# A new order of work for three engines in the mixer of a streaming encoder step

## Chip, cores and metric

The kernel runs on one core of a Trainium2 chip. The metric is the device time of one execution in microseconds (us), here the median of three runs. The engines are named as in the profile: PE is TensorE's matmul, PEld its weight load, DVE is VectorE, ACT is ScalarE, POOL is GpSimd and SP is SyncE, which here only issues DMAs.

## What is computed

One layer of a hybrid encoder, for 2048 new frames and 32 decode frames: a mixer (projection of the input, latent attention with rotary parts, and RWKV-7 heads with a chunked linear recurrence), then attention, a first layer norm, a two-level mixture of experts and a second layer norm. The change touches only the mixer. Cut to what matters there:

```
proj = x @ w_in                          # queries, latents, rotary key, RWKV rows
q    = rms_norm(c_q) @ w_uq ; ckv = rms_norm(c_kv)
q_pe, kpe = rotary(...)
u    = pr + mu * (previous row of pr - pr)
a, decay, g = small products of u through tanh / sigmoid / exp
kk   = k * k_k, normalized per head
S    = S * decay + (S @ -kk) (kk*a)^T + v k^T ;  y = S @ r    # 64-row chunks
rw   = (group_norm(y) + bonus) * g
```

## The kernel before

`mixer` works on 17 tiles of 128 rows. The work on a tile is split into three stages: `project` (letter a), `rwkv` (letter b) and `heads_out` (letter c). Step i of the loop, written out 19 times, runs a on tile i, b on tile i-1 and c on tile i-2, so the stages overlap between tiles. I call one such step a round; in the steady part a round begins with the first matmul of `project`.

On each engine the three stages are Python generators, cut into pieces by `yield`. `layered` goes through a string of letters, and each letter issues the next piece of that stage: `for c in order: if c in gens: next(gens[c], None)`. When the string is used up, the pieces that remain are issued, all of a first, then b, then c. So the strings `PE_ORDER`, `ACT_ORDER`, `VEC_ORDER` and `SP_ORDER` (lines 59 to 63) are the order in which each engine's queue holds its work, and an engine executes its queue in that order. GpSimd has one stage in this loop and an empty string. Waits are on semaphores that count named steps (`t.w(avec, "xT")` waits for VectorE's step of this tile, `t.w0` for that of the tile before).

The pieces that matter here:

- PE, stage a, 48 pieces. Most are half chains of a projection (`proj`, L813: four matmuls of 128x128 by 128 columns, each two records in the trace). In order: six half chains of the queries (cq), the rotary key part, four half chains of the latents (ckv), one piece that sums the rotary key and the squares (L854 to L859, waiting for ACT's `kpe_part` and DVE's `sq_sum`), 28 half chains of the RWKV rows (pr, groups 3, 1, 0, 2), four pieces `q_nope` (L879) and four `q_pe` (L887). The last of these, qp3, marks `q_pe`. The first piece waits for `xT` of this tile.
- PE, stage b, 27 pieces of 64-row matmuls: `lora`, `kk_norm` and `bonus_sum` (L900), the gram matrices (L985, L906), five levels of a triangular solve (Z L1009, U L1017), and then G0, SA0, state_add0, y0, G1, SA1, state_add1, y1 (L920 to L953). Each SA waits for ACT's copy of G (L780), each state_add for ACT's copy of SA (L783).
- DVE, stage a, nine pieces, of which the last two are `q_rope` (L1101 to L1103, which waits for PE's `q_pe`) and `xT` (L1108, four transposes of the next x tile). Stage b has 39 pieces, among them `u_low`, `u_pad` (L1127, which waits for the DMA of the masks and the initial state), `v_turned` (L1135), `log_w` (L1139); stage c has `y_centred`, `y_rs` (a reciprocal, L1247), `y_normed`, `gated`.
- ACT has nine pieces of a (squares, `kpe_part`, `rms_root`, the copies pr3, pr1, pr0, pr2, `edges`, `q_nope`), 19 of b and three of c.
- SP issues all DMAs of the mixer in `SP_ORDER`: the next x tile when `xT` is done, then the state, then the masks, `keep` and the initial state of the next tile.

Of the kernel before, what the change touches and what calls it, by code (L numbers as in the profile page):

```python
# [55 lines left out]
LEVELS = 6  # L56


PE_ORDER = ("aacaabcaaaaaaabaaabaaaaaaaaaaaaaaabababbbaabaaababbbabababab"
            "abababaababbbabbbb")  # L60
ACT_ORDER = "bbbcbbcbbbaabbbbbaacaaaabbbabbb"
VEC_ORDER = "bcbbbbbcbabbbbbcabbbbbcbbbbbbbbbbbabbabababbbbbabaab"
SP_ORDER = "bbcaabbbacaaaaab"


# [210 lines left out]
def layered(eng, count, stages, order):  # L276

    for _, _, steps, _ in stages:
        if steps is not None:
            eng.sem_inc(steps.sem, steps.per)  # L280
    deepest = max(lag for _, lag, _, _ in stages)

    def once(i):
        gens, turns = {}, []
        for letter, lag, steps, body in stages:
            if isinstance(i, int) and not 0 <= i - lag < count:
                continue
            turns.append(Turn(eng, steps, i - lag))
            gens[letter] = body(turns[-1])
        for c in order:  # L290
            if c in gens:
                next(gens[c], None)
        for g in gens.values():
            for _ in g:
                pass
        for t in turns:
            if t.own is not None:
                t.own.whole()

    for i in range(count + deepest):  # L300
        once(i)
# [89 lines left out]
def mixer(nc, io, scr):  # L391
    ahead = scr["first_of_attention"] = first_of_attention(nc)

    with ExitStack() as ctx:
# [283 lines left out]
        def _(a):  # L678
# [124 lines left out]

            layered(a, NT, (("a", 0, aact, project), ("b", 1, act, rwkv), ("c", 2, oact, heads_out)), ACT_ORDER)

        @block.tensor
        def _(pe):
# [244 lines left out]
            pe.wait_ge(w_part[4], 32)  # L1052
            layered(pe, NT, (("a", 0, aten, project), ("b", 1, ten, rwkv), ("c", 2, oten, heads_out)), PE_ORDER)

        @block.vector
        def _(v):
# [198 lines left out]

            layered(v, NT, (("a", 0, avec, project), ("b", 1, vec, rwkv), ("c", 2, ovec, heads_out)), VEC_ORDER)

# [1350 lines left out]
```

How the kernel before makes its waits and increments, by code:

```python
    def _wait(self, counts, name, turn):  # L198
        v = self.known.get((counts.sem.name, name, turn))
        if v is None:
            v = counts.done(self.i + turn, name) if name else counts.done(self.i + turn)
        self.eng.wait_ge(counts.sem, v)
# [1 line left out]
    def do(self, ins, name):  # L204
        self.own.mark(ins, name)
        self.eng.wait_ge(self.own.sem, self.own.done(self.i, name))
# [314 lines left out]
        @block.sync  # L522
# [11 lines left out]
                consts.go(sp.dma_start(w_wa[hs], io["w_wa"][hs, 512 * r:512 * r + 512]))  # L534
                consts.go(sp.dma_start(cst[hs], io["cst"].rearrange("p (a n) -> p a n", a=7)[hs, :, hs]))
                consts.go(sp.dma_start(one64[hs], io["ident"][hs, hs]))
                consts.go(sp.dma_start(levs[hs], io["levs"].rearrange("p (a n) -> p a n", a=LEVELS)
                                      [hs, 0:LEVELS - 1, 32 * r:32 * r + 32]))
            consts.go(sp.dma_start(w_g[:], io["w_g"]))
            for k in (1, 0, 2):
                c0, c1 = w_cols[k]
                sp.dma_start(w_in[:, :, c0:c1], w_src[:, :, c0:c1]).then_inc(w_part[k], 16)
            sp.dma_start(w_uq[:], io["w_uq"].rearrange("p (a n) -> p a n", a=CQ)).then_inc(w_queries, 16)
            sp.wait_ge(first_x, 2)
            def x_load(tile):
# [91 lines left out]
            for d in (mla_out, rwkv_out, edge_out, state_out):  # L639
                sp.wait_ge(d.sem, d.done(NT - 1))
            sp.wait_ge(x_in.sem, x_in.done(NT + 1))
# [805 lines left out]
        @block.scalar  # L1447
        def _(a):
            a.wait_ge(setup, 6)
            def turn(t):
```

## Time and profile before

| | us |
|---|---|
| median of three runs | 3215.45 (3214.1 to 3217.09) |
| the profiled execution's own time | 3219.8 |
| its span, first to last instruction | 3217.8 |
| steady rounds of the mixer, 2 to 16 (15 rounds) | 142.8 to 1312.6 |
| last round of `rwkv`, without `project` | 1312.6 to 1386.6 |

The span is cut into instructions per engine; a gap on an engine is listed with what ended it. Matmul ends are modelled, so start-to-start times on PE are safer than idle times there. The granted clock of PE is 1.00 at 2.4 GHz and 0.50 at 1.2 GHz.

### The profile page before, as it was taken

The page shows a single profiled execution, that of the slowest core. Times are in us where ns is not written, and L with a number is a line of the kernel's source. Part 1 is how long each engine was busy: PE and PEld are TensorE (multiplying, and loading weights), DVE is VectorE, ACT ScalarE, POOL GpSimd, SP SyncE. Part 2 cuts the span into 40 slices and gives each one's busy share as a digit, 9 for nine tenths or more (in the row PEclk, how much of TensorE's full clock was granted, in tenths as well). Part 3 has the DMA queues.
Part 4 walks back from the last instruction along what each step waited for, and adds up shares of the span by engine and source line. Part 5 has one row for each costly group of instructions (what it writes and reads, how often), then busy time and mean ns, then how long its engine had stood idle before and what let it go on. Part 6 is the DMA issues. An engine that isn't in the chain of part 4 may idle for free. (4 is left out here: it accounts for less than half of the span.)

```text
span 3217.8 us, 65907 instructions
## 1 busy us (share of the span) xinstructions
PE 2905.5 (90%) x26600; PEld 2216.2 (69%) x26600; DVE 1740.2 (54%) x3821; ACT 970.5 (30%) x2497; POOL 529.4 (16%) x554
## 2 busy tenths in 40 slices
PE   6999999999999999669999898989976999999990
PEld 6888888888888888545555555545544777777770
DVE  1666666666666666648686877822235222222225
ACT  2333333333333333234343434412220111111115
POOL 0000010000000000000000000001112545555540
PEclk9999999999999999779999999999987999999995
DMA  6121111111121211420101010034325999896447
GB/s 195 34 39 37 37 37 37 38 37 38 37 39 37 39 37 37 100 87 2 39 1 36 4 31 6 1 116 131 127 93 203 289 331 336 268 286 174 101 92 248
DMA packets 337224, 310.21 MB, mean 96 GB/s; under 512 B 235200, under 2 KB 290528, under 8 KB 322528
## 3 DMA queue, kind: packets, MB, share of 16 engines
q1 hardware_dynamic: 315424, 238.88, 24.2%
q0 software_dynamic: 21504, 67.13, 9.1%
q8 instruction: 217, 3.56, 0.5%
q14 instruction: 79, 0.65, 0.1%
HBM read 208.12 MB, written 84.42 MB: 91 GB/s over the span
## 5 line engine op out<-in xcount | busy, mean ns | idle before, releaser
L813 PEld LDWEIGHTS mx_bank<-mx_xT,mx_w_in 128*128 128x128 f32 x5168 | 606.7, 195 | 83.9 <-issue 60.5
L813 PE MATMUL mx_bank<-mx_xT,mx_w_in 128*128 128x128 f32 x5168 | 647.9, 283 | 18.0 <-DVEq L280 14.5
L2310 DVE STREAM_TRANSPOSE ex_xT<-ex_x 128x256 f32<-128x256 f32 x256 | 141.6, 611 | 329.6 <-DMA ex_x<-scr_hx,ex_idx 329.6
L1496 PE MATMUL at_bank<-pl_kT,pl_qT 128*128 128x512 f32 (+5 forms) x656 | 289.9, 528 | 2.3 <-issue 2.3
L1468 ACT ACTIVATE at_PQ<-at_bank,at_nms 128x512 f32<-128x512 f32 (+5 forms) x328 | 192.7, 595 | 253.6 <-DVE at_nms L1596 252.1
L2158 POOL DMA_INDIRECT ex_x<-scr_hx,ex_idx x256 | 244.9, 957 | 114.9 <-issue 76.5
L2241 PE MATMUL ex_gate<-pl_wg,ex_xT 128*128 x1024 | 234.2, 382 | 13.7 <-DVE ex_xT L2310 11.5
L2241 PEld LDWEIGHTS ex_gate<-pl_wg,ex_xT 128*128 128x128 f32 x1024 | 195.8, 192 | 68.7 <-issue 45.0
L2265 PE MATMUL ex_down<-pl_wd,ex_hT 128*128 x512 | 230.3, 593 | 1.5 <-ACT ex_hT L2193 1.5
L2241 PE MATMUL ex_up<-pl_wu,ex_xT 128*128 x1024 | 231.6, 380 | 0.0
L1527 PEld LDWEIGHTS at_bank<-at_PT,at_vals 128*64 128x64 f32 (+1 forms) x2208 | 117.7, 137 | 151.6 <-issue 78.1
L1639 DVE COPY at_PT<-at_bank 128x512 f32<-128x512 f32 (+3 forms) x328 | 196.4, 600 | 45.1 <-PE at_bank L1508 27.5
L2241 PEld LDWEIGHTS ex_up<-pl_wu,ex_xT 128*128 128x128 f32 x1024 | 190.4, 191 | 22.9
L1508 PE MATMUL at_bank<-pl_at_ident,at_PQ 128*128 128x128 f32 x1104 | 184.9, 283 | 22.8 <-ACT at_PQ L1468 13.4
L2201 ACT ACTIVATE ex_y<-ex_down,kept_onehot 128x512 f32<-128x512 f32 x128 | 81.0, 684 | 410.6 <-PE ex_down L2265 410.6
L1508 PEld LDWEIGHTS at_bank<-pl_at_ident,at_PQ 128*128 128x128 f32 x1104 | 126.4, 141 | 107.5 <-issue 44.8
L1592 DVE TENSOR_REDUCE at_mx<-at_bank 128x1 f32<-128x512 f32 (+5 forms) x328 | 188.5, 575 | 15.8 <-PE at_bank L1496 10.5
L709 ACT ACTIVATE mx_pr<-mx_bank 128x256 f32<-128x256 f32 (+1 forms) x68 | 37.0, 544 | 509.0 <-PE mx_bank L813 499.6
L1527 PE MATMUL at_bank<-at_PT,at_vals 128*64 128x128 f32 (+1 forms) x2208 | 166.1, 283 | 26.2 <-DVE at_o_sb L1614 26.2
L664 POOL TENSOR_TENSOR mx_AR<-mx_u,mx_ep 128x512 f32<-128x512 f32 x17 | 20.0, 1175 | 964.1 <-DVE mx_kh L1153 964.1
L2265 PEld LDWEIGHTS ex_down<-pl_wd,ex_hT 128*128 128x128 f32 x512 | 97.4, 190 | 96.6 <-issue 93.4
L2169 POOL DMA_INDIRECT scr_acc<-ex_y,kept_tokens x64 | 103.3, 1615 | 271.8 <-ACT ex_y L2201 130.9
(310 smaller groups left out, 4506.5 us busy)
## 6 DMA issues: line engine op xcount, KB each, us to landing
pl_wg<-in_w_eg SPq DMA_DIRECT2D x32, 1024.0 KB, 6.0
pl_wu<-in_w_eu SPq DMA_DIRECT2D x32, 1024.0 KB, 8.9
pl_wd<-in_w_ed SPq DMA_DIRECT2D x32, 1024.0 KB, 13.7
mx_x<-in_x SPq DMA_DIRECT2D x76, 128.0 KB, 3.8
pl_ro_x<-in_x SPq DMA_DIRECT2D x17, 512.0 KB, 4.1
scr_hx<-ro_h SPq DMA_DIRECT2D x17, 512.0 KB, 2.6
scr_acc<-ro_ha SPq DMA_DIRECT2D x17, 512.0 KB, 3.1
co_r<-scr_acc SPq DMA_DIRECT2D x17, 512.0 KB, 5.7
```

The source lines that it names most:

```text
L813: ins = pe.matmul(dst, w_in[:, k, col:col + n], xT[:, k, :], start=(k == 0), stop=(k == KC - 1))
L1468: ins = a.activation(PQ[:, n % NP, 0:full], b[:, 0:full], ACT.Exp, bias=bias, scale=SCALE, accum_out=sums[:, j, h, 1 + gi:2 + gi])
L1496: t.mark(pe.matmul(bank[n % SB][:, 0:wd], qT[h][keys(h), j * P:(j + 1) * P], kT[h][keys(h), k0 * P:k0 * P + wd], start=True, stop=True), f ...
L1508: ins = pe.transpose(bank[SB + n % TB][0:rows, c:c + P], PQ[:, n % NP, c:c + rows], ident[:, :])
L1527: ins = pe.matmul(bank[7][64 * h:64 * h + 64, 0:P], vals[0:rows, k0 + s, 64 * h:64 * h + 64], PT[0:rows, m % NPT, s, :], start=(gi == 0 an ...
L1592: t.do(v.tensor_reduce(mx[:, 1 + gi:2 + gi], b[:, 0:wd], AX.X, ALU.max), f"max{n}")
L1639: ins = v.tensor_copy(PT[:, n % NPT, 0:full, :], b[:, 0:full * P].rearrange("p (a n) -> p a n", a=full))
L2158: x_in[s].go(g.indirect_dma_start(x[s][:, k, :], None, rows, bass.IndirectOffsetOnAxis(ap=idx[:, at:at + 1], axis=0)))
L2169: y_add[s].go(g.indirect_dma_start(scr["acc"], bass.IndirectOffsetOnAxis(ap=tokens[:, at:at + 1], axis=0), y[s][:], None, compute_op=ALU.add))
L2241: ins = pe.matmul(b[s][:, 0:FE], xT[s][:, k, :], wv[:, k * FE:(k + 1) * FE], start=(k == 0), stop=(k == KC - 1))
L2265: ins = pe.matmul(down_b[n][:, :], hT[s][:, m, :], wv[:, m * D + n * 512:m * D + (n + 1) * 512], start=(m == 0), stop=(m == FC - 1))
L2310: ins = v.transpose(xT[s][:, :, 32 * h:32 * h + 32], x[s][:, h, :].rearrange("p (i k) -> p k i", k=KC))
```

## The change

```diff
-PE_ORDER = ("aacaabcaaaaaaabaaabaaaaaaaaaaaaaaabababbbaabaaababbbabababab"
-            "abababaababbbabbbb")
-ACT_ORDER = "bbbcbbcbbbaabbbbbaacaaaabbbabbb"
-VEC_ORDER = "bcbbbbbcbabbbbbcabbbbbcbbbbbbbbbbbabbabababbbbbabaab"
+PE_ORDER = ("acaaabacaaabaaabaaaaaaaaaaaaaaaabbbbaabaabaaababbbababababab"
+            "aaabaabaababbbbbbb")
+ACT_ORDER = "bbbcbbbcbabbabbababcaaaabbabbbb"
+VEC_ORDER = "cbbbbbbbbcabbbbcbbabbbbcbbbbbbbbbababababbabbbbbbaab"
+SP_ORDER = "bcbbaabaabaacaab"
 SP_ORDER = "bbcaabbbacaaaaab"
```

No instruction is added or removed. Written out as pieces (a stage's own order never changes):

```
PE, start      before: cq0 cq0' y_mean cq1 cq1' lora_wa y_var cq2 cq2' kpe ckv0 ckv0' ckv1 ckv1' lora_g
                       SUMS pr3 pr3' kk_norm ...
               after:  cq0 y_mean cq0' cq1 cq1' lora_wa cq2 y_var cq2' kpe ckv0 lora_g ckv0' ckv1 ckv1' kk_norm
                       SUMS pr3 pr3' ...
PE, middle     before: pr0_2 bonus_sum pr0_2' gram_l pr0_3 gram_b0 gram_b1 gram_k0 pr0_3' pr2_0 gram_k1
               after:  pr0_1 bonus_sum gram_l gram_b0 gram_b1 pr0_1' pr0_2 gram_k0 pr0_2' pr0_3 gram_k1
PE, end        before: Z5 qn3 U5 qp0 qp1 SA0 qp2 state_add0 y0 G1 qp3 SA1 state_add1 y1
               after:  qn3 Z5 qp0 qp1 U5 qp2 SA0 state_add0 y0 G1 SA1 state_add1 y1 | qp3
ACT            w_tanh before y_root; cq_sq before kh_gain; kk_sq before ckv_sq and kpe_part;
               rms_root before kk_root; pr3 before g_out; q_nope before G1
DVE            y_centred before u_low; v_turned and log_w before y_rs (all before sq_sum);
               pr_edge after kk_normed; k_hat before gated; rms, cq_normed, ckv_normed, kpe
               and ckv_turned each one or two steps of the solve earlier
```

A ' marks the second half of a chain; SUMS is the piece of L854 to L859. The bar before qp3 marks the end of the string: the new `PE_ORDER` has 47 letters a for 48 pieces. `SP_ORDER` is assigned twice, and the second line is the old one.

## Rows read from the trace of the kernel before

**Rows 1.** The page, part 1: busy us, share of the span, instructions

```profile
PE 2905.5 (90%) x26600; PEld 2216.2 (69%) x26600; DVE 1740.2 (54%) x3821; ACT 970.5 (30%) x2497; POOL 529.4 (16%) x554
```

**Rows 2.** Windows: us, PE PEld DVE ACT POOL busy, clock, DMA share, GB/s

```profile
142.80:1312.60 1169.80, 1128.42 (x16294) 1013.77 (x16292) 752.32 (x1367) 387.27 (x902) 84.44 (x60) 0.99 0.20 38
924.30:1000.70 76.40, 74.31 (x1090) 66.79 (x1086) 49.98 (x92) 25.77 (x60) 5.63 (x4) 1.00 0.20 38
843.60:924.30 80.70, 77.06 (x1090) 68.93 (x1086) 49.96 (x92) 25.77 (x60) 5.63 (x4) 0.96 0.20 38
```

**Rows 3.** Waits of PE in 142.8 to 1312.6: us, times, longest

```profile
PE mx_bank L854 <- ACT mx_kp L700: 21.9, 15, 1.5
PE mx_bank L858 <- DVE mx_sq L1069: 11.4, 12, 2.3
PE mx_bank L939 <- ACT mx_SA L783: 7.2, 15, 0.5
```

**Rows 4.** Timeline, start of the loop's second round (start us, us, engine, line)

```profile
66.89 0.42 DVE L1101 TENSOR_TENSOR mx_qp<-mx_bank,mx_rope 128x256 f32<-128x256 f32 x1 [15.35 <-PE mx_bank L887]
...
68.27 1.98 DVE L1108 STREAM_TRANSPOSE mx_xT<-mx_x 128x256 f32<-128x256 f32 x4
...
70.30 3.65 PEld L813 LDWEIGHTS mx_bank<-mx_xT,mx_w_in 128*128 128x128 f32 x32 [3.64 <-DVE mx_xT L1108]
```

**Rows 5.** Timeline of DVE at the start of the round at 924.30

```profile
932.42 0.17 DVE L1127 TENSOR_TENSOR mx_u<-mx_u,mx_masks 128x4 f32<-128x4 f32 x1 [3.15 <-DMA mx_s_init<-in_s_init]
...
935.84 3.35 DVE L1247 RECIPROCAL mx_yq<-mx_yq 128x512 f32<-128x512 f32 x1
...
940.68 0.69 DVE L1139 SCALAR_TENSOR_TENSOR mx_lw<-mx_lw,mx_masks 128x512 f32<-128x512 f32 x1
```

**Rows 6.** Timeline of PE in that round, the sums and `kk_norm`

```profile
940.12 0.43 PE L854 MATMUL mx_bank<-mx_kp,mx_sel 128*64 128x128 f32 x2 [1.46 <-ACT mx_kp L700]
...
943.13 1.08 PE L900 MATMUL mx_bank<-mx_t,mx_cst 64*64 64x512 f32 x4
944.13 2.05 PE L813 MATMUL mx_bank<-mx_xT,mx_w_in 128*128 128x128 f32 x16
```

**Rows 7.** Timeline of ACT in that round: the square that `kk_norm` waits for

```profile
939.97 0.62 ACT L762 ACTIVATE mx_t<-mx_kk 128x512 f32<-128x512 f32 x1
```

**Rows 8.** DMAs of the initial state: issue in that round; landing over 15 rounds

```profile
930.01 0.43 SPq L611 DMA_DIRECT2D mx_s_init<-in_s_init  x1
...
DMA to landing us min/median/max: 2.2/2.7/4.5
```

**Rows 9.** Timeline of PE in that round, changes between stages a and b

```profile
967.76 2.95 PE L813 MATMUL mx_bank<-mx_xT,mx_w_in 128*128 128x128 f32 x24
970.63 1.12 PE L1009 MATMUL mx_bank<-mx_BB,mx_L 64*64 64x32 f32 x32
...
972.77 1.12 PE L1017 MATMUL mx_bank<-mx_Z,mx_T 64*64 64x32 f32 x32
973.73 0.31 PE L920 MATMUL mx_bank<-mx_Sp,mx_AR 64*64 64x64 f32 x4
...
975.69 1.16 PE L813 MATMUL mx_bank<-mx_xT,mx_w_in 128*128 128x128 f32 x8
976.78 1.12 PE L1017 MATMUL mx_bank<-mx_Z,mx_T 64*64 64x32 f32 x32
977.83 1.16 PE L813 MATMUL mx_bank<-mx_xT,mx_w_in 128*128 128x128 f32 x8
```

**Rows 10.** Timeline of PE, end of that round: SA0, qp2, then SA1, state_add1

```profile
991.31 0.68 PE L927 MATMUL mx_bank<-mx_Gs,mx_BB 64*64 64x64 f32 x16
991.92 0.94 PE L887 MATMUL mx_bank<-mx_cq,mx_w_uq 128*128 128x128 f32 x6
...
997.07 0.68 PE L927 MATMUL mx_bank<-mx_Gs,mx_BB 64*64 64x64 f32 x16
998.23 0.33 PE L939 MATMUL mx_bank<-mx_SA,mx_bt 64*64 64x64 f32 x4 [0.48 <-ACT mx_SA L783]
```

## The prediction

> **What bounds the kernel now.** I read the page first: PE is busy for 90% of the span, its weight loads for 69% and no other engine for more than 54% [rows 1]. The windows then give the mixer by itself. In the 15 steady rounds, 1169.8 us together or 78.0 us each, PE is busy for 1128.4 us, so at most 41 us of idle time can be won there, and the clock is 0.99 of full [rows 2]. The waits say where that idle time lies: 21.9 us before the rotary-key sum, which waits for ACT, 11.4 us before the sums of squares right behind it, which wait for DVE, and 7.2 us before state_add, which waits for ACT's copy of SA [rows 3]. So PE is the bound, and it stands still twice per round: some 15 us after the start of a round, and briefly at its end. Two neighbouring rounds show the spread: 76.4 us at full clock, 80.7 us at 0.96 [rows 2]. The longer one has a later sum of squares, and half clock right after the wait.
>
> Why is the sum of squares late? DVE's chain begins with `u_pad`, which waits for the initial state. Its DMA is issued at 930.01, 5.7 us after the round's start, behind the loads of x, the store of the state and two small loads, and lands 2.2 to 4.5 us after its issue [rows 8]. `u_pad` runs at 932.42, and the 3.35 us reciprocal `y_rs` stands between it and the squares [rows 5]. The loads of x wait for DVE's `xT`, and so does PE's first matmul of the round. Everything early in a round thus runs from the end of `xT`.
>
> **The change, part by part.** It moves pieces and adds none, so each term is a wait that comes or goes, or a change between kinds of matmul on PE.
>
> *SP and POOL.* They keep their order: the second `SP_ORDER` line overwrites the first, and POOL's string is empty. Three engines change, not five. The chain that begins with the load of the initial state therefore still starts from `xT`.
>
> *PE's last piece, qp3.* The new string has 47 letters a for 48 pieces, so qp3 is issued behind y1, as the round's last work. Before, SA1, state_add1 and y1 stood behind it. DVE still does `q_rope`, which waits for qp3, and only then `xT`; the next round's first matmul waits for `xT`. The trace of before has this order once: the loop's first round has only stage a, so there qp3 is last as well. DVE starts `q_rope` at 66.89, the four transposes run from 68.27 to 70.25, and the weight load starts at 70.30 after 3.64 us of idle [rows 4]. I take 3.6 us per round. Rounds 1 to 15 are followed by one with stage a: 15 x 3.6 = **+54.0 us**. Nothing is left in PE's queue to cover it. DVE's queue holds `q_rope` and `xT` back to back, and SP has no part in it.
>
> *PE's start.* `kk_norm` moves ahead of the sums, and `lora_g` some three half chains forward. The sums of squares still come last there. On DVE, `log_w`, 0.69 us [rows 5], now runs ahead of `y_rs` and the squares; `v_turned` was ahead of the squares before. So the sum is some 0.7 us later after the round's start. But `kk_norm`, 1.0 us from start to start [rows 6], is done by then and no longer comes behind it. Net -0.3 us per round, **-4.5 us**. `kk_sq`, 0.62 us [rows 7], is put ahead of `kpe_part` on ACT. That is covered: by my chain of ACT's rows `kpe_part` ends about 15.6 us into the round, and DVE's squares at 17 us or later (estimates). If that cover goes, it costs at most the 0.6. `kk_norm` itself will wait for `kk_sq` for about half a us (estimate), inside the same time.
>
> *DVE's `y_centred` ahead of `u_low`.* `u_low` now waits for PE's `y_mean`, and ACT's tanh, its lora product and `g_sig` queue behind that. DVE has 3.15 us of idle before `u_pad` [rows 5], more than the 0.7 us that this costs. I take 0; with that cover gone it would be 0.7 us a round.
>
> *The middle.* `bonus_sum` and `gram_l` come 2 to 4 half chains earlier on PE, and `pr3` and `g_out` wait for `pr_edge`, which now follows `kk_normed`. By my chain the product for `bonus_sum`, the `b_hat` for `gram_l` and `pr3` for the group that reuses its bank are each still 0.7 to 1.1 us early (estimates). I take 0. The bounds are -0.3 and +1 us a round.
>
> *Fewer changes of stage on PE.* A half chain between two b pieces takes 1.09 us (975.69 to 976.78). Three in a row take 2.87, so the inner ones take (2.87 - 1.09) / 2 = 0.89: two edges cost 0.20. A solve piece between two a pieces takes 1.05 us (976.78 to 977.83), one followed by another b piece 0.96 (972.77 to 973.73) [rows 9]. One excursion from a to b and back thus costs about 0.3 us. Behind the sums there were 16 such excursions per round and there are 13 now: -0.9 us, **-13.5 us**. The one added ahead of the sums lies in the wait.
>
> *PE's end.* Without qp2 and qp3 as fillers, state_add0 follows SA0 directly, and SA1 follows G1. Where state_add1 already follows SA1 directly, SA takes 1.16 us from start to start against 0.61 with a filler behind it, 0.55 more [rows 10]. G1 to SA1 has no row; ACT's copy is of the same kind, so I take 0.6, with bounds 0.4 and 0.8. Together +1.15 us, **+17 us**.
>
> *SP's queue.* `q_nope` on ACT moves ahead of G1, so its stores clear SP's queue sooner. In a few rounds that brings the loads of x forward by some tenths: **-2 us**, between 0 and -10.
>
> *Clock.* 0.01 of 1170 us is about 12 us that PE loses now at half clock. After the change there is a little less idle at the sums, but 3.6 us of idle at each boundary. The one such idle in the trace, ahead of 70.30, was not followed by half clock. I take no change: **0**, from -10 to +25.
>
> Sum: 54.0 - 4.5 - 13.5 + 17 - 2 = +51 us on the span of 3217.8. The profiled execution took 3219.8 us, 0.14% over the median of the runs, and a difference carries over: 3215.45 + 51 gives **3267 us**.
>
> **A rule against the matmul's busy time.** By PE's busy time a steady round has 2.8 us to win; PEld is busy only 1013.8 of 1169.8 us [rows 2]. The Trainium skill (Perfetto Trace Analysis, Identifying the Most-Contended Engine) says to judge TensorE's headroom by the weight loads' busy share, because pipelined matmuls mislead. By that there would be up to 156 us to win. The rows on changes of stage bear it out in part, since about 6 of PEld's 10 us of idle per round are such changes; the order removes only three of 20.
>
> **The rivals.** *The boundary wait is hidden* (faster). Place: the first matmul behind qp3. If `xT` were done when PE gets there, the other terms remain, 51 - 54 = -3 us, and the relief of the early chain could bring it to about -40: 3175 to 3212 us. It decides once the wait is under 0.2 us. For it: the end of a round was just balanced before. Against it: DVE's order and the waits, and the idle in [rows 4]. 0.05.
>
> *The waits at the sums vanish* (slower by little). ACT's early work starts sooner before a round, and SP's queue is emptier. If the chain to the squares gained 2 us, the 33.3 us of [rows 3] and the 12 us of clock would go: 51 - 33 - 12 + 4.5 (already counted) = +10, 3226 us. Against it: the load of the initial state starts from `xT`, as PE does. 0.13.
>
> *Half clock at every boundary* (slower by more). For it: half clock followed the waits at the sums in several rounds. The round at 0.96 of the clock kept PE busy 77.06 us against 74.31 for the same 1090 matmuls [rows 2], so half clock cost it 2.75 us. PE waits at the sums anyway, which covers about 1 us of that (estimate); 1.7 us a round are +25: 3292 us. Against it: the one such idle in the trace. The Trainium skill (TensorE: Matmul & The Clock Gate, Why this matters for your kernels) advises against idle gaps between bursts of matmuls because the clock falls back; by that rule this rival holds. The gap ahead of 70.30 [rows 4] disagrees. 0.14.
>
> **How the numbers follow.** The forecast has 0.68, with its own range 3250 to 3283 (the bounds of the end, the middle and SP). With the second and third rival's times the range is 3230 to 3294. A measurement of this kernel can tell about 0.2%, 6.4 us, from no change. Faster takes the first rival but for its edge, 0.04; within 0.2% are that edge and the low part of the second rival, 0.05; the rest, 0.91, is slower.
>
> **What would show it.** In the changed profile, each steady round should start with about 3.6 us of PE idle ended by `mx_xT`, some 54 us in PE's waits where there was none. L854 should wait for little, L858 for DVE's squares some 1 us, L939 twice as much as now (some 14 us), L927 some 8 us for ACT's copy of G. Rounds should take 81 to 82 us instead of 78.0. No wait for `mx_xT`, or rounds under 78 us, would prove the forecast wrong.

## The result, and the profile after

The changed kernel is **faster**, by 0.8%: 3187.66 and 3189.56 us against a median of 3214.77 for the kernel before on the same chip, a ratio of 0.9918 with a 95% interval of [0.9894, 0.9941], some 26 us. Two more executions of the changed kernel, both at 3241 us, and one of e11 below, at 5015 us, were disturbed and are left out by the comparisons and medians. A second set of four on another chip, below, gave 0.9918 again. The forecast was 3267 us, with 0.04 on faster.

One statement ahead of the prediction is wrong, and the forecast hung on it. The new `PE_ORDER` has 48 letters a, not 47: in writing it out as pieces I lost two letters, "ab", at the break between its two lines. PE's end of a round is in truth:

```
before:  ... Z5 qn3 U5 qp0 qp1 SA0 qp2 state_add0 y0 G1 qp3 SA1 state_add1 y1
after:   ... Z5 qn3 qp0 U5 qp1 qp2 SA0 qp3 state_add0 y0 G1 SA1 state_add1 y1
```

So qp3 moves three pieces forward, ahead of state_add0, y0 and G1, instead of three pieces back. The list for DVE is off as well: `ckv_turned` comes five pieces of the solve earlier, not one or two (it follows Z3 instead of U5).

Part 1 of the page of the changed kernel (busy us, share of the span, instructions; its span is 3185.8 us), beside [rows 1]:

```profile
PE 2883.6 (91%) x26600; PEld 2202.1 (69%) x26600; DVE 1738.2 (55%) x3821; ACT 970.2 (30%) x2497; POOL 522.3 (16%) x554
```

The page can't say where the time went: the other engines do what they did, and PE's busy time fell by 22 us with the same 26600 matmuls. The windows can. The 15 steady rounds of the changed kernel together, then two neighbouring ones, in the columns of [rows 2]:

```profile
143.50:1285.50 1142.00, 1106.72 (x16292) 999.34 (x16290) 750.40 (x1365) 386.96 (x902) 77.82 (x60) 1.00 0.20 39
904.30:980.40 76.10, 73.79 (x1090) 66.63 (x1086) 50.01 (x91) 25.75 (x60) 5.18 (x4) 1.00 0.20 39
828.20:904.30 76.10, 73.79 (x1090) 66.63 (x1086) 50.01 (x91) 25.76 (x60) 5.19 (x4) 1.00 0.21 40
```

The steady rounds take 1142.0 us instead of 1169.8, which is 27.8 of the 32.0 us between the two spans (the profiled execution of before was 5 us over its median, so the medians differ by less). Every one takes 76.09 us within 0.02, where they ran from 76.25 to 80.7. Of the 27.8 us, 26.6 lie in a round's front, by which I mean the stretch from its first matmul to the end of pr3's second half chain, with the sums and `kk_norm` inside it in either kernel: its mean fell from 21.36 to 19.59 us. The clock is 1.00. Before, seven stretches at half clock lay in these rounds, five of 3.4 us and two of 6.8 us, all in the front and 30.7 us together; now there is none. Now PE's waits in these rounds (us, times, longest), to read against [rows 3]:

```profile
PE mx_bank L901 <- ACT mx_t L763: 20.1, 15, 1.3
PE mx_bank L928 <- ACT mx_Gs L781: 7.2, 15, 0.5
PE mx_bank L940 <- ACT mx_SA L784: 7.2, 15, 0.5
```

Lines stand one further down than before. The two waits at the sums, 33.3 us, are gone. In their place `kk_norm`, now ahead of the sums, waits 20.1 us for ACT's square. A short wait of SA1 for ACT's copy of G is new. There is no wait for `xT`.

Where the early start comes from is read on SP, which issues its DMAs in order. Its timeline in the changed kernel, for the round that starts at 904.30:

```profile
896.87 1.29 SPq L594 DMA_DIRECT2D scr_qT<-mx_qn  x2
900.15 1.74 SPq L599 DMA_DIRECT2D scr_qT<-mx_qp  x4
902.19 4.30 SPq L550 DMA_DIRECT2D mx_x<-in_x  x4
...
908.20 0.43 SPq L612 DMA_DIRECT2D mx_s_init<-in_s_init  x1
```

And SP in the kernel before, for the round at 924.30:

```profile
920.82 1.29 SPq L593 DMA_DIRECT2D scr_qT<-mx_qn  x2
922.15 2.02 SPq L598 DMA_DIRECT2D scr_qT<-mx_qp  x4
924.23 3.87 SPq L549 DMA_DIRECT2D mx_x<-in_x  x4
```

Before, the stores of q_nope went out 3.5 us ahead of the round's end, those of q_pe right behind them, and the loads of x at the boundary (-0.1 us). After, the stores go 7.4 us ahead, and the loads of x 2.1 us ahead; the load of the initial state follows at 3.9 us into the round instead of 5.7 [rows 8]. DVE in the same round of the changed kernel, with its `xT`, `u_pad`, the reciprocal `y_rs` and the squares:

```profile
900.16 2.01 DVE L1109 STREAM_TRANSPOSE mx_xT<-mx_x 128x256 f32<-128x256 f32 x4
...
910.71 0.17 DVE L1128 TENSOR_TENSOR mx_u<-mx_u,mx_masks 128x4 f32<-128x4 f32 x1 [1.33 <-DMA mx_s_init<-in_s_init]
...
915.44 3.35 DVE L1248 RECIPROCAL mx_yq<-mx_yq 128x512 f32<-128x512 f32 x1
...
920.46 0.29 DVE L1070 TENSOR_TENSOR mx_sq<-mx_sq 128x128 f32<-128x128 f32 x1 [1.02 <-ACT mx_sq L700]
```

`xT` ends at 902.17 and the loads of x start at 902.19: they wait for nothing else. `u_pad` runs 6.4 us into the round, against 8.1 in [rows 5], after 1.33 us of idle instead of 3.15, and DVE has 1 us to spare ahead of the squares. All of DVE's idle time ahead of `u_pad` in the 15 rounds (us, times) in the changed kernel is 15.3 us, where the same line of the kernel before says 56.5:

```profile
  DMA mx_s_init<-in_s_init: 15.3, 14
```

The initial state no longer sets the sums. What does is ACT. The changed kernel's ACT timeline in that round:

```profile
913.16 1.28 ACT L798 ACT_TABLE_LOAD   x1
914.45 0.69 ACT L798 ACTIVATE mx_yq<-mx_bank,mx_par 128x512 f32<-128x512 f32 x1
915.16 1.28 ACT L753 ACT_TABLE_LOAD   x1
916.45 1.14 ACT L753 ACTIVATE mx_aa<-mx_bank,mx_negh 128x128 f32<-128x128 f32 x4
...
919.55 0.61 ACT L763 ACTIVATE mx_t<-mx_kk 128x512 f32<-128x512 f32 x1
```

From 913 to 920 ACT has no idle time, and 2.6 of these seven us are table loads. Its PE timeline shows who waits: `kk_norm` at the front, and at the round's end SA0 (971.33), its filler qp3 (971.94), state_add0 without a wait, and SA1 and state_add1 with one each.

```profile
920.22 1.07 PE L901 MATMUL mx_bank<-mx_t,mx_cst 64*64 64x512 f32 x4 [1.34 <-ACT mx_t L763]
921.22 0.43 PE L855 MATMUL mx_bank<-mx_kp,mx_sel 128*64 128x128 f32 x2
...
971.33 0.68 PE L928 MATMUL mx_bank<-mx_Gs,mx_BB 64*64 64x64 f32 x16
971.94 0.94 PE L888 MATMUL mx_bank<-mx_cq,mx_w_uq 128*128 128x128 f32 x6
972.81 0.33 PE L940 MATMUL mx_bank<-mx_SA,mx_bt 64*64 64x64 f32 x4
...
976.77 0.68 PE L928 MATMUL mx_bank<-mx_Gs,mx_BB 64*64 64x64 f32 x16 [0.48 <-ACT mx_Gs L781]
977.93 0.33 PE L940 MATMUL mx_bank<-mx_SA,mx_bt 64*64 64x64 f32 x4 [0.48 <-ACT mx_SA L784]
```

### The profile page after: what moved, and what is told of

Same layout as the page of the kernel before. It is cut to its first block and busy times, and to the rows that moved or that the text cites. A ratio compares the mean times of both kernels' runs of the same rounds, so it can differ in the third digit from the quotient of the medians.

```text
span 3185.8 us, 65923 instructions
## 1 busy us (share of the span) xinstructions
PE 2883.6 (91%) x26600; PEld 2202.1 (69%) x26600; DVE 1738.2 (55%) x3821; ACT 970.2 (30%) x2497; POOL 522.3 (16%) x554
## 5 line engine op out<-in xcount | busy, mean ns | idle before, releaser
L2242 PE MATMUL ex_gate<-pl_wg,ex_xT 128*128 x1024 | 233.6, 381 | 13.7 <-DVE ex_xT L2311 11.4
L1593 DVE TENSOR_REDUCE at_mx<-at_bank 128x1 f32<-128x512 f32 (+5 forms) x328 | 188.6, 575 | 15.9 <-PE at_bank L1497 10.5
L665 POOL TENSOR_TENSOR mx_AR<-mx_u,mx_ep 128x512 f32<-128x512 f32 x17 | 20.1, 1181 | 1000.2 <-DVE mx_kh L1154 1000.2
```

The lines of the kernel that those rows point to most:

```text
L1593: t.do(v.tensor_reduce(mx[:, 1 + gi:2 + gi], b[:, 0:wd], AX.X, ALU.max), f"max{n}")
L2242: ins = pe.matmul(b[s][:, 0:FE], xT[s][:, k, :], wv[:, k * FE:(k + 1) * FE], start=(k == 0), stop=(k == KC - 1))
```

## The experiments

All ratios are to the kernel before on the same chip, with 95% intervals. "Round" is the mean steady round of the profiled execution, "front" as above, "sums" PE's waits at `kk_norm` and the sums together over 15 rounds.

| kernel | ratio | median us | round | front | sums | clock |
|---|---|---|---|---|---|---|
| before | 1 | 3214.77 | 78.0 | 21.36 | 33.3 | 0.99 |
| changed | 0.9918 [0.9894, 0.9941] | 3188.6 | 76.1 | 19.59 | 20.1 | 1.00 |
| e1: the order forecast | 1.0157 [1.014, 1.0174] | 3272.63 | 80.9 | 20.60 | 3.4 | 0.97 |
| e2: PE's order alone | 0.9968 [0.9952, 0.9984] | 3208.98 | 77.4 | 20.89 | 27.8 | 0.99 |
| e3: ACT's and DVE's alone | 1.0053 [1.0033, 1.0072] | 3238.74 | 79.2 | 22.53 | 37.6 | 0.98 |
| e4: qp3 early alone | 1.0052 [1.0032, 1.0072] | 3238.73 | 78.8 | 21.82 | 37.2 | 0.98 |
| e11: q_nope early alone | 0.998 [0.9962, 0.9997] | 3205.84 | 76.9 | 20.28 | 27.7 | 1.00 |
| e5: qp3 and q_nope early | 0.9961 [0.9948, 0.9973] | 3200.75 | 76.7 | 19.69 | 22.2 | 1.00 |
| e6: changed, q_nope late | 0.9971 [0.9962, 0.9981] | 3206.03 | 77.4 | 20.81 | 28.7 | 0.99 |
| e8: changed, new SP order | 0.9923 [0.9905, 0.9941] | 3190.11 | 76.1 | 19.59 | 20.1 | 1.00 |
| e7: changed, y_root later | 0.9884 [0.9867, 0.99] | 3176.41 | 75.1 | 18.53 | 4.2 | 1.00 |
| e9: e7, squares earlier | 0.9889 [0.9863, 0.9914] | 3179.9 | 75.6 | 18.18 | 0 | 1.00 |
| e10: e9, qp3 behind G1 | 0.9877 [0.9851, 0.9903] | 3177.78 | 75.3 | 18.18 | 0 | 1.00 |
| e12: changed again | 0.9918 [0.989, 0.9946] | 3188.84 | 76.1 | 19.60 | 20.3 | 1.00 |

### e1: the order that I forecast

```diff
-PE_ORDER = ("acaaabacaaabaaabaaaaaaaaaaaaaaaabbbbaabaabaaababbbababababab"
-            "aaabaabaababbbbbbb")
+PE_ORDER = ("acaaabacaaabaaabaaaaaaaaaaaaaaaabbbbaabaabaaababbbababababaa"
+            "abaabaababbbbbbb")
```

> The order that the forecast was made for: the changed kernel, but with qp3 as the last piece of PE's round, behind y1. Theory A (my costs were right, and only the place of qp3 was read wrongly): 3.6 us of PE idle ended by mx_xT at each of 15 boundaries, rounds of 81 to 82 us, about 3267 us (3240 to 3290), and the wait at the sums stays. Theory B (a gap at the boundary is made good at the sums, which then wait for nothing): rounds of 78 us, 3215 to 3225 us.

Measured: 3272.63 us, 50.7 over the kernel before beside it. The forecast's sum was +51. (Beside qp3, the q pieces ahead of it come one piece of the solve earlier than in the changed kernel, as the list ahead of the prediction has them.) The windows of its steady rounds and PE's waits there:

```profile
147.70:1361.80 1214.10, 1140.17 (x16290) 1019.08 (x16290) 745.17 (x1358) 384.37 (x893) 77.81 (x60) 0.97 0.19 37
```

```profile
PE mx_bank L814 <- DVE mx_xT L1109: 51.8, 15, 3.5
PE mx_bank L940 <- ACT mx_SA L784: 14.5, 30, 0.5
PE mx_bank L928 <- ACT mx_Gs L781: 7.3, 15, 0.5
PE mx_bank L901 <- ACT mx_t L763: 3.4, 6, 0.7
```

With qp3 really last, PE waits 3.5 us for `xT` at each of 15 boundaries, 51.8 us in all, and twice per round for SA: the lines that the prediction named. The sum holds partly by luck, though. The waits at the sums, which it took nearly whole, shrink from 33.3 to 3.4 us, since PE, at half clock for a part of the way, gets there later; and half clock, which it took as unchanged, comes at every boundary, for 3.4 to 6.8 us and 78.5 us in all: PE is busy 11.8 us longer than in [rows 2].

### e2 and e3: PE's order alone, ACT's and DVE's alone

```diff
 e2, from the kernel before: the new PE_ORDER
 e3, from the kernel before: the new ACT_ORDER and VEC_ORDER
```

> The kernel before with the new PE order alone. Theory A (the gain is PE's order: qp3 early, so xT, the x loads and the initial state come early, and kk_norm ahead of the sums): kk_norm waits for kk_sq, which stands behind kpe_part in ACT's old order, about 0.4 us a round more than in the changed kernel; rounds of 76.5 us, 3190 to 3198 us. Theory B (the three orders only work together): 3205 us or more.

> The kernel before with the new ACT and DVE orders and PE's old one. Theory A (the gain is PE's order): xT is as late as before, u_pad still waits for the initial state until 8 to 10 us into the round, log_w now stands ahead of the squares, so the sums come 0.5 to 0.7 us later and half clock stays: 3215 to 3235 us. Theory B (ACT's and DVE's orders carry the gain): 3190 to 3200 us.

Measured: -0.32% and +0.53%. The whole change is -0.82%, so the parts don't add up: each needs the other. In e2 `xT` ends 2.2 us ahead of the boundary, but the loads of x start 0.2 to 1.6 us behind it: `u_pad` still ends 8.2 to 10.6 us into the round, as before (8.0 to 10.4), `kk_norm` waits 1.8 us, and seven rounds have half clock. In e3 PE still comes to the rotary key's sum first, but ACT now does `kk_sq` ahead of `kpe_part`, so that wait grows from 21.9 to 31.4 us; the time is 3.7 us above the range that I gave. PE's new order, early qp3 with it, brings 0.3% by itself, and the next runs ask why no more.

### e4, e11 and e5: two moves, each alone and both

```diff
 e4, from the kernel before
-            "abababaababbbabbbb")
+            "abababaabaabbbbbb")
 e11, from the kernel before
-ACT_ORDER = "bbbcbbcbbbaabbbbbaacaaaabbbabbb"
+ACT_ORDER = "bbbcbbcbbbaabbbbbaacaaaabbabbbb"
 e5: both
```

> The kernel before with one piece moved: qp3 from behind G1 to ahead of state_add0. Theory A (the late sums of squares came from xT, through the x loads and the initial state): xT ends about 2 us ahead of the round's end, u_pad runs at 6 us into the round instead of 8 to 10, the wait for the squares (11.4 us in all) and the half clock go, SA1 waits 0.5 us for ACT's G1: rounds of 76.5 us, 3190 to 3200 us. Theory B (the early loads do not matter): only the wait of SA1 is added, 3220 to 3225 us.

> The kernel before with two pieces moved: qp3 ahead of state_add0 on PE and q_nope ahead of G1 on ACT. Theory A (the gain is SP's queue: the stores of q_nope, then those of q_pe, then the x loads, then the initial state; with qp3 alone the queue still waited for q_nope, 3.2 us ahead of the round's end): the x loads start 2 us ahead of the round's end, u_pad runs at 6 to 7 us instead of 8 to 10, the wait for the squares and the half clock go, PE waits for kpe_part alone; rounds of 76.2 to 76.7 us, ratio to before 0.990 to 0.994. Theory B (the early part of the new orders is what counts): ratio 1.000 to 1.006, as with qp3 alone.

> The kernel before with q_nope ahead of G1 on ACT, and PE's old order. Theory A (both must be early, since the x loads wait for xT, which waits for qp3): the x loads start at the round's end as before, u_pad runs at 8 to 10 us, ratio to before 0.997 to 1.002. Theory B (q_nope alone cleared SP's queue): ratio 0.992 to 0.996.

My first theory of the gain, that an early qp3 alone ends `xT` early and so starts everything early, **fell** with e4: I expected 3190 to 3200 us, or 3220 to 3225 if early loads don't matter, and it took 3238.73, slower than before. SP's timeline in e4 at a boundary where PE's first matmul starts at 697.04:

```profile
692.03 0.43 SPq L588 DMA_DIRECT2D out_edge_out<-mx_edge  x1
693.86 1.29 SPq L593 DMA_DIRECT2D scr_qT<-mx_qn  x2
695.19 3.08 SPq L598 DMA_DIRECT2D scr_qT<-mx_qp  x4
698.32 3.27 SPq L549 DMA_DIRECT2D mx_x<-in_x  x4
```

`xT` ends at 694.80 there, 2.2 us ahead of the boundary, but the loads of x start 3.5 us after it. SP stands from 692.46 to 693.86 at the stores of q_nope, which ACT computes behind its copy of G1, and the stores of q_pe and the loads of x queue behind them. `u_pad` then waits 60.6 us in all, more than the 56.5 of before, and PE waits 15.0 us for DVE's squares instead of 11.4 and, as expected, 7.3 us for ACT's copy of G1. With q_nope ahead of G1 as well (e5, first matmul at 678.91), SP shows:

```profile
669.46 3.55 SPq L583 DMA_DIRECT2D out_ckv_out<-mx_cw  x4
...
674.18 1.29 SPq L593 DMA_DIRECT2D scr_qT<-mx_qn  x2
675.51 2.02 SPq L598 DMA_DIRECT2D scr_qT<-mx_qp  x4
677.58 4.35 SPq L549 DMA_DIRECT2D mx_x<-in_x  x4
```

q_nope is done at 670.75 and no longer holds the queue; the loads of x start 1.3 us ahead of the boundary, `u_pad` waits 28.5 us, PE no longer waits for the squares, half clock is gone and every round takes 76.62 or 76.63 us. What is late next in the queue is the stores of the latents, which go out at 669.46, right behind DVE's transposes of them, 9.4 us ahead of the boundary; from there to the loads of x the queue has no gap. In the whole change DVE does these transposes five pieces of the solve earlier, the same stores go out 21.1 us ahead (883.16), and the loads of x start 2.1 us ahead. The four cases are 1, 1.0052 (qp3 early), 0.998 (q_nope early) and 0.9961 (both): a loss and a small gain make a larger gain together. I had expected 0.990 to 0.994 for both; one of 48 pieces on PE and one of 31 on ACT carry about half of the change. In the front they carry nearly all of it: 19.69 us, where the change has 19.59 and before 21.36. What they lack lies behind the front, where a round of e5 takes 0.44 us longer than one of the change (see *Changes of stage* below).

### e6: the changed kernel without the early q_nope

```diff
-ACT_ORDER = "bbbcbbbcbabbabbababcaaaabbabbbb"
+ACT_ORDER = "bbbcbbbcbabbabbababcaaaabbbabbb"
```

> The changed kernel with one piece moved back: q_nope behind G1 on ACT. Theory A (SP's queue): the x loads start at the round's end again, u_pad runs at 8 to 10 us, the squares end at 17 to 18.5 us because log_w and y_rs stand ahead of them, half clock comes back: rounds of 77.5 to 79 us, ratio to before 1.000 to 1.010. Theory B (q_nope does not matter): 0.990 to 0.994, as the changed kernel.

Measured: 0.9971, so one piece on ACT, for which PE has no wait in the profile of the change, gives back over half of the gain (0.9923 on the same chip for e8, which takes the time of the change; 15.9 us less). `u_pad` ends 7.9 to 10.6 us into the round again, PE waits 8.8 us for the squares again, and half clock is back in five stretches. That is what the SP theory says, with a loss a little smaller than I expected (1.000 to 1.010).

### e8: the order of SP that the change assigns first

```diff
-SP_ORDER = "bbcaabbbacaaaaab"
```

> The changed kernel with the second SP_ORDER line taken out, so that SP's new order takes effect. It moves the loads of first and rope behind the tokens of v, the tokens of k behind the stores of kpe and the latents, and the store of rw behind that of q_nope. Theory A (the x loads and the initial state, which decide, keep their places): rounds of 76.1 us, ratio to before 0.990 to 0.994. Theory B (the late tokens of k delay state_add0, or the shorter queue brings the loads forward): rounds over 77 us or under 75.7 us.

Measured: 0.9923 beside 0.9918, rounds of 76.1 us. Without its second `SP_ORDER` line the change would take the same time.

### e7: one ACT piece later, and e9 and e10 behind it

```diff
 e7, from the changed kernel: y_root behind a_tanh
-ACT_ORDER = "bbbcbbbcbabbabbababcaaaabbabbbb"
+ACT_ORDER = "bbbcbbbbcabbabbababcaaaabbabbbb"
 e9, from e7: y_rs and y_normed behind kk_norm2 on DVE
-VEC_ORDER = "cbbbbbbbbcabbbbcbbabbbbcbbbbbbbbbababababbabbbbbbaab"
+VEC_ORDER = "cbbbbbbbbabbbbccbbabbbbcbbbbbbbbbababababbabbbbbbaab"
 e10, from e9: qp2 behind SA0, qp3 behind G1 on PE
-            "aaabaabaababbbbbbb")
+            "aaabaabababbbabbb")
```

> The changed kernel with y_root moved behind a_tanh on ACT. The tanh of a then needs no table load of 1.28 us of its own ahead of kk_sq; the load moves to exp_pos, where ACT is idle for 2.4 us. Theory A (a round is now bound by ACT's chain from y to kk_sq, 1.3 us of wait at kk_norm): the wait shrinks to 0.2 us or less, rounds of 74.8 to 75.2 us, about 16 us less than the changed kernel, ratio to before 0.985 to 0.988. Theory B (the load only moves, and delays exp_pos, b_hat and gram_l): rounds of 76 us, ratio 0.990 to 0.994.

> y_root behind a_tanh on ACT as in the last run, and on DVE the reciprocal y_rs moved behind kk_norm2, so that the squares no longer stand behind it. Theory A (what is left at the sums is the squares behind y_rs, 0.3 us a round): the sums wait for nothing, rounds of 74.6 to 74.8 us, 4 to 6 us under the run with y_root alone, ratio to before 0.985 to 0.988. Theory B (kk_rs starts later and gram_l waits for b_hat): rounds of 75 us or more.

> As the run before it, and PE's end as in the old kernel: qp2 behind SA0, qp3 between G1 and SA1. xT is late again (0.1 us ahead of the round's end), so the x loads and the initial state are, too, and u_pad runs at 8 to 10 us. Theory A (a late initial state costs only through y_rs ahead of the squares and the chain behind them, which now has 2 to 3 us to spare): the wait of SA1 for ACT's G1 goes (0.6 us), one more change of stage costs 0.3, rounds of 74.2 to 74.6 us. Theory B (a late initial state costs in any order): rounds of 75 to 77 us with a spread, and half clock.

e7 tests that ACT sets the front now, and **is 12 to 14 us faster than the changed kernel**: 0.9884 [0.9867, 0.99] beside 0.9923 [0.9905, 0.9941] for e8 on the same chip. ACT's timeline in e7, in a round that starts 11.0 us earlier in the trace than the one above:

```profile
902.01 1.12 ACT L753 ACTIVATE mx_aa<-mx_bank,mx_negh 128x128 f32<-128x128 f32 x4
903.15 1.28 ACT L798 ACT_TABLE_LOAD   x1
904.45 0.69 ACT L798 ACTIVATE mx_yq<-mx_bank,mx_par 128x512 f32<-128x512 f32 x1
...
906.94 0.62 ACT L763 ACTIVATE mx_t<-mx_kk 128x512 f32<-128x512 f32 x1
...
908.46 1.28 ACT L767 ACT_TABLE_LOAD   x1
911.68 0.64 ACT L767 ACTIVATE mx_ep<-mx_en 128x520 f32<-128x520 f32 x1 [1.94 <-DVE mx_en L1149]
```

The number of table loads is the same, but only one lies ahead of the square. The other runs at 908.46 in time that ACT idles anyway: the activation behind it still waits 1.94 us for DVE. `kk_norm`'s wait is gone, the front is 1.06 us shorter, and what remains are 0.28 us a round for DVE's squares.

e9 takes those away too, and the front falls to 18.18 us, but the round rises to 75.6, where I expected 74.6 to 74.8. A wait that I hadn't named takes their place, ahead of the chains of group 0, which reuse pr3's bank. In e9's PE timeline:

```profile
925.90 2.27 PE L814 MATMUL mx_bank<-mx_xT,mx_w_in 128*128 128x128 f32 x18 [0.65 <-ACT mx_pr L710]
```

ACT's pr3 follows DVE's `pr_edge`, which follows `kk_normed`, and the 3.35 us reciprocal `y_rs` now lies ahead of that: 9.7 us over 15 rounds. e10 then fills the new gap of SA1 with qp3, which makes `xT` and the initial state late again: `u_pad` ends 7.3 to 9.3 us into the round. The squares still end 15.29 us into every round, there is no half clock, and the round falls to 75.3 (expected 74.2 to 74.6, without the wait for pr3, which is 9.7 us here too). So in this order the late initial state costs nothing; it cost where the reciprocal behind it lay ahead of the squares. e7, e9 and e10 can't be told apart in time; e7 is the simplest, and all three beat both kernels.

### e12: the changed kernel once more

> The changed kernel once more, beside the three others on the same chip. Both theories: rounds of 76.1 us, ratio to before 0.990 to 0.995; it gives the distance to the runs with y_root later.

Measured: 0.9918, from 3186.39 to 3195.63 us. The gain holds on a second chip.

## Why the prediction was wrong, point by point

**The step that failed** is the one headed *PE's last piece, qp3*: "so qp3 is issued behind y1, as the round's last work", +54.0 us. The price was right (3.6 us a round forecast, 3.5 measured in e1); the place was not. The string has its 48th a, and qp3 stands between SA0 and state_add0; so `xT` is done 2.2 us ahead of the boundary, and PE waits for it at none of the 15 boundaries. It was counted in a list from which two letters had been lost. Without that term the sum is -3 us. The rival in which the boundary wait is hidden, 3175 to 3212 us, holds the result, though not by its own reason: nothing hides the wait, the order doesn't make it. It had 0.05, since I took a count of letters for certain. The test that the prediction named (no wait for `mx_xT`, or rounds under 78 us) came out against it twice.

**SP's queue** is the second step, mis-sized: -2 us, down to -10. It was priced beside a late `xT`, where clearing the queue gains little. With `xT` early as well, the two together moved the loads of x from the boundary to 2.1 us ahead of it. Taking the early q_nope out of the change alone costs 0.5%, some 16 us (e6 beside e8); put alone into the kernel before, where `xT` is late, it brings 0.2% (e11), inside the bounds that I gave.

**The sums.** That `kk_norm` ahead of the sums saves its 1.0 us behind them was right in kind. But the squares were to come last, and ACT's square `kk_sq` does: `kk_norm` waits 1.34 us, not 0.5. The squares' 11.4 us of [rows 3] are gone, which I allowed only in the second rival. `y_centred` ahead of `u_low` costs nothing, as forecast: the cover that the prediction named, DVE's idle time ahead of `u_pad`, shrank from 3.15 to 1.33 us and held.

**Changes of stage.** The count of 16 and 13 behind the sums holds for the true string as well; two more excursions stand ahead of the sums, where the wait of `kk_norm` covers them. The price holds too. From `bonus_sum` to the first piece of the solve (970.63 in [rows 9]) the change has one excursion fewer with the same seven half chains. In PE's timeline of before, then of the change:

```profile
957.73 1.08 PE L900 MATMUL mx_bank<-mx_t,mx_cst 64*64 64x512 f32 x4
```

```profile
935.63 1.07 PE L901 MATMUL mx_bank<-mx_t,mx_cst 64*64 64x512 f32 x4
...
948.19 1.12 PE L1010 MATMUL mx_bank<-mx_BB,mx_L 64*64 64x32 f32 x32
```

That is 12.90 us against 12.56. It is 12.9 in every round of before, e4 and e5, and 12.6 in every round of the change and of e2, so PE's order does it. Behind the front two excursions fewer are nearly cancelled by SA1's lost filler, so the 15 rounds gain only 27.8 - 26.6 = 1.2 us there.

**PE's end.** SA0 keeps a filler (qp3), so only G1 to SA1 lost its own. Its wait is 0.48 us, 7.2 us in all, and the term is half of the 17. With the true string, the prediction's own prices give about -12 us (-4.5 - 13.5 + 8.5 - 2), so over half of the gain comes from what it priced too low or at nothing: the early loads of x, the shorter wait at the sums and the clock.

**The middle** shows no wait, as forecast; the 0.34 us that it lost belong to the changes of stage. What lies behind the steady rounds takes 1901.0 us instead of 1905.9, within the 1898 to 1911 us of the other kernels profiled here.

**The clock** was taken as 0 and gained. Half speed for 30.7 us loses at most 30.7 / 2 = 15 us, less what fell in waits; with less waiting and a constant round they are gone. Of the 26.6 us in the front, the waits are 13.2 (33.3 to 20.1), which leaves some 13 for the clock (an estimate, since the ends of matmuls are modelled). The third rival, half clock at every boundary, which I gave 0.14 against the gap ahead of 70.30 [rows 4], is what e1 shows under the forecast's order: clock 0.97, half clock at every boundary. The Trainium skill (TensorE: Matmul & The Clock Gate, Why this matters for your kernels) warns of idle gaps between bursts of matmuls; e1 agrees. The single gap of before was a poor sample: every kernel here has the same idle of 3.64 us at that place, and in 11 of the 14 profiled (not in before, e5 and e9) half clock begins there, at most 1.5 us behind the gap. In the changed kernel, whose gap ends at 69.56 (columns of [rows 2]):

```profile
71.05:74.45 3.40, 3.40 (x18) 3.40 (x18) 0.26 (x1) 1.85 (x7) 0.00 (x0) 0.50 1.02 156
```

**Weight loads' headroom.** The 15 rounds lost 27.8 us of time but only 14.4 us of PEld's busy time (1013.8 to 999.3). Most of what the change won was idle or slow time at the front.

What stays open: how the half of the gain that e5 lacks divides among the other moves. Of the 0.54 us a round by which e5 is longer than the change, 0.10 lie in the front, where `kk_norm` ahead of the sums and the earlier transposes of the latents could act, and 0.44 behind it, where PE's old order has one excursion more (0.34 us by the lines above). No run tried these moves one by one.

## What to carry to other kernels

Before an order is priced, count its pieces by program and set each total against what the code issues: two lost letters turned a gain into a forecast loss. In an order written by hand for several engines, a piece made early pays only when everything ahead of its DMAs in the issuing queue is early too; follow the queue, not the piece, and expect moves that lose alone to win together. On ACT, put functions that need another table where the load falls into idle time: that one step, y_root behind a_tanh, was worth 12 to 14 us more.

## What the runs showed of the hardware

- A table load on ACT (1.28 us) runs ahead of the wait of the activation that needs it: in e7 it starts at 908.46, and the activation at 911.68 after 1.94 us of further idle time. Its place in the order decides whether it costs anything.
- Where PE shows no wait that hangs on a DMA and the clock is 1.00 throughout, the rounds are all alike: 76.09 us within 0.02 in the changed kernel, 75.02 in e7, 76.62 in e5, against 76.25 to 80.7 before. That the spread of before came from when the initial state landed, and from half clock behind the waits for it, fits these rows; it was not tried by itself. e1, with half clock at every boundary, spreads as well (80.4 to 81.7 us).
- Going from matmuls of 128 rows to some of 64 rows and back costs PE about 0.3 us: 12.90 us against 12.56 for the same pieces with one such excursion fewer.
- The same gap is not always followed by half clock: 3.64 us of idle ahead of the second round was in 11 of 14 profiled kernels, and was not in three.
- A piece done earlier need not save time: e4 has `xT` done 2.2 us ahead of the boundary and is 0.5% slower, since the loads behind it still wait in SP's queue and SA1 lost its filler (7.3 us).
